# State-space scan: the carried state read out without decay, the decay applied to the result in pair rows

### What is the reference?

```python
a_cs = jnp.cumsum(dt_c * a, axis=2)                       # per head and position
xdt = x_c.astype(jnp.float32) * dt_c[..., None]
decay = jnp.exp(jnp.where(mask, seg, -jnp.inf))           # seg[l, s] = a_cs[l] - a_cs[s]
cb = jnp.einsum("bclgn,bcsgn->bcgls", c_c, b_c).astype(jnp.float32)
y_diag = jnp.einsum("bcghls,bcsghp->bclghp", cb[:, :, :, None] * decay, xdt)
decay_to_end = jnp.exp(a_cs[:, :, -1:] - a_cs)
states = jnp.einsum("bclgn,bclgh,bclghp->bcghpn", b_c.astype(jnp.float32), decay_to_end, xdt)
chunk_decay = jnp.exp(a_cs[:, :, -1])
prev = chunk_state_scan(...)                              # the state carried into each chunk
y_off = jnp.einsum("bclgn,bcghpn,bclgh->bclghp", c_c.astype(jnp.float32), prev, jnp.exp(a_cs))
y = y_diag + y_off + x_c.astype(jnp.float32) * d
y = y.reshape(bsz, seqlen, SSD_WIDTH) * jax.nn.silu(z.astype(jnp.float32))
# then an RMS norm over each of the two groups of 512 channels
```

### What was edited?

The carried state is no longer read out with a decayed C for each head. TensorE multiplies the state of two heads at a time (128 columns) with the undecayed C, into `SD_UPD`, a PSUM region that the state update also uses. VectorE multiplies the result by the exponentiated decay rows and adds it to `sd_y`, after the head products. For this the decay rows are also loaded in pair rows (`sd_ea`: on partitions 0 to 63 those of the even heads, on 64 to 127 those of the odd ones, two buffers), by two more broadcast loads in each chunk. `sd_bc` now has one buffer, and its load and the load of `x12` are issued at other points. ScalarE exponentiates `sd_ea` (1024 columns) in place of `sd_bc` (2048), and computes `sd_cd`.

```diff
@@ -1819,10 +1819,10 @@
                 act.dma_start(scratch["xbc2"][k * P:(k + 1) * P, :], xb[:, k, 4:]).then_inc(S("xbc2_stored"), 16)
 
 
-        (sd_bc0, sd_bc1, sd_s, sd_x, sd_z, sd_xdt, sd_xdd, sd_y, sd_sq, sd_prev, sd_bt, sd_cb, _, sd_rs, sd_dtr,
-         sd_dt, sd_dta, sd_acs, sd_e, sd_t, sd_u, sd_z2, sd_raw, sd_cd, sd_bias, sd_a) = carve(
-            2048, 2048, 2048, 1536, *[1024] * 6, 256, 256, 48, 256, 1024, *[128] * 8, *[16] * 3)
-        sd_bc = [sd_bc0, sd_bc1]
+        (sd_bc, sd_ea0, sd_ea1, sd_s, sd_x, sd_z, sd_xdt, sd_xdd, sd_y, sd_sq, sd_prev, sd_bt, sd_cb, _, sd_rs, sd_dtr,
+         sd_dt, sd_dta, sd_acs, sd_e, sd_t, sd_u, sd_z2, sd_raw, sd_cd0, sd_cd1, sd_bias, sd_a) = carve(
+            2048, 1024, 1024, 2048, 1536, *[1024] * 6, 256, 256, 48, 256, 1024, *[128] * 8, *[16] * 4)
+        sd_ea, sd_cd = [sd_ea0, sd_ea1], [sd_cd0, sd_cd1]
         h16 = lambda ap: ap.rearrange("p (h c) -> p h c", h=SSD_HEADS)
         g2 = lambda ap: ap.rearrange("p (g h c) -> p g h c", g=2, c=P)
         x12 = sd_x.rearrange("p (k c) -> p k c", k=NXB)
@@ -1836,8 +1836,11 @@
                 sp.dma_start(dst, src).then_inc(S("mixer_consts"), 16)
 
         def bc_load(sp, c):
-            rows = scratch["acs"][:, c * CH:(c + 1) * CH].unsqueeze(0).to_broadcast([P, SSD_HEADS, CH])
-            sp.dma_start(h16(sd_bc[c % 2]), rows).then_inc(S(f"ssd_bc_in{c % 2}"), 16)
+            rows = scratch["acs"][:, c * CH:(c + 1) * CH]
+            sp.dma_start(h16(sd_bc), rows.unsqueeze(0).to_broadcast([P, SSD_HEADS, CH])).then_inc(S("ssd_bc_in0"), 16)
+            for e in range(2):
+                sp.dma_start(k8(sd_ea[c % 2])[e * SSD_HD:(e + 1) * SSD_HD], rows.rearrange("(k e) c -> e k c", e=2)[e].unsqueeze(0)
+                             .to_broadcast([SSD_HD, KT, CH])).then_inc(S("ssd_bc_in1"), 16)
 
         def ssd_rows_act(act):
             t0 = plan.p["dt"]["t0"]
@@ -1910,16 +1913,16 @@
             for c in range(NCH):
                 if c:
                     sp.wait_ge(S("ssd_ce"), c)
+                    sp.wait_ge(S("mx_y"), c)
                 sp.dma_start(x12, chunk_at("xbc2", c, 0, NXB)).then_inc(S("mx_in"), 16)
                 if c == 0:
-                    bc_load(sp, 1)
                     wait_stored(sp, "z")
                 else:
-                    if c + 1 < NCH:
-                        sp.wait_ge(S("mx_y"), c)
-                        bc_load(sp, c + 1)
                     sp.wait_ge(S("ssd_gated"), c)
                 sp.dma_start(k8(sd_z), chunk_at("z", c)).then_inc(S("mx_side_in"), 16)
+                if c + 1 < NCH:
+                    sp.wait_ge(S("ssd_ea"), c + 1)
+                    bc_load(sp, c + 1)
                 for m in (2 * c + 2, 2 * c + 3):
                     if m < 16:
                         load_tile(sp, "qkv", m // 2, m % 2)
@@ -1930,14 +1933,14 @@
 
             def segments(c):
                 acs = sd_acs[:, c * SSD_HEADS:(c + 1) * SSD_HEADS].unsqueeze(2).to_broadcast([P, SSD_HEADS, P])
-                dve.wait_ge(S(f"ssd_bc_in{c % 2}"), 16 * (c // 2 + 1))
-                nc.vector.tensor_tensor(h16(sd_s), h16(sd_bc[c % 2]), acs, ALU.subtract)
+                dve.wait_ge(S("ssd_bc_in0"), 16 * (c + 1))
+                nc.vector.tensor_tensor(h16(sd_s), h16(sd_bc), acs, ALU.subtract)
                 dve.drain()
                 nc.vector.tensor_scalar(sd_s, sd_s, 0.0, None, ALU.min).then_inc(S("ssd_seg"), 1)
             segments(0)
             for c in range(NCH):
                 dt = sd_dt[:, c * SSD_HEADS:(c + 1) * SSD_HEADS].unsqueeze(2).to_broadcast([P, SSD_HEADS, SSD_HD])
-                ea = sd_bc[c % 2]
+                ea = sd_ea[c % 2]
                 dve.wait_ge(S("mx_turned"), c + 1)
                 nc.vector.tensor_tensor(h16(sd_xdt), h16(PP[0][:, :]), dt, ALU.mult)
                 nc.vector.tensor_tensor(sd_cb.rearrange("p (g c) -> p g c", g=2), SD_CB.rearrange("p (g c) -> p g c", g=2),
@@ -1949,23 +1952,23 @@
                 dve.drain()
                 nc.vector.tensor_tensor(g2(sd_s), g2(sd_s), sd_cb.rearrange("p (g c) -> p g c", g=2).unsqueeze(2)
                                         .to_broadcast([P, 2, 8, P]), ALU.mult).then_inc(S("mx_s_ready"), 1)
-                dve.wait_ge(S("ssd_ea"), c + 1)
-                nc.vector.tensor_copy(sd_cd, h16(ea)[:, :, CH - 1])
-                dve.drain()
-                nc.vector.tensor_tensor(g2(ea), g2(ea), x12[:, XBC_C:XBC_C + 2, :].unsqueeze(2).to_broadcast([P, 2, 8, P]), ALU.mult)
                 if c:
                     dve.wait_ge(S("mx_stored"), 16 * c)
                 nc.vector.tensor_tensor(k8(sd_y), x12[:, 0:KT, :], col("d_skip").unsqueeze(2).to_broadcast([P, KT, CH]), ALU.mult)\
                     .then_inc(S("ssd_ce"), 1)
                 dve.drain()
                 dve.wait_ge(S("mx_y"), c + 1)
+                dve.wait_ge(S("ssd_ea"), c + 1)
+                nc.vector.tensor_tensor(ea, ea, SD_UPD, ALU.mult).then_inc(S("ssd_carried"), 1)
                 nc.vector.tensor_tensor(sd_y, sd_y, PP[0][:, :], ALU.add)
+                dve.drain()
+                nc.vector.tensor_tensor(sd_y, sd_y, ea, ALU.add)
                 dve.drain()
                 dve.wait_ge(S("mx_side_in"), 16 * (c + 1))
                 nc.vector.tensor_tensor(sd_y, sd_y, sd_z, ALU.mult).then_inc(S("ssd_gated"), 1)
                 if c + 1 < NCH:
                     segments(c + 1)
-                nc.vector.tensor_tensor(h16(sd_prev), h16(sd_prev), sd_cd.unsqueeze(2).to_broadcast([P, SSD_HEADS, SSD_HD]), ALU.mult)
+                nc.vector.tensor_tensor(h16(sd_prev), h16(sd_prev), sd_cd[c % 2].unsqueeze(2).to_broadcast([P, SSD_HEADS, SSD_HD]), ALU.mult)
                 dve.drain()
                 dve.wait_ge(S("mx_update"), c + 1)
                 nc.vector.tensor_tensor(sd_prev, sd_prev, SD_UPD, ALU.add).then_inc(S("ssd_state"), 1)
@@ -1982,7 +1985,9 @@
             def decays(c):
                 act.wait_ge(S("ssd_seg"), c + 1)
                 nc.scalar.activation(sd_s, sd_s, ACT.Exp).then_inc(S("ssd_dec"), 1)
-                nc.scalar.activation(sd_bc[c % 2], sd_bc[c % 2], ACT.Exp).then_inc(S("ssd_ea"), 1)
+                act.wait_ge(S("ssd_bc_in1"), 32 * (c + 1))
+                nc.scalar.activation(sd_ea[c % 2], sd_ea[c % 2], ACT.Exp)
+                nc.scalar.activation(sd_cd[c % 2], h16(sd_bc)[:, :, CH - 1], ACT.Exp).then_inc(S("ssd_ea"), 1)
             decays(0)
             for c in range(NCH):
                 act.wait_ge(S("mx_turned"), c + 1)
@@ -2029,11 +2034,14 @@
                 pe.wait_ge(S("ssd_ce"), c + 1)
                 for h in range(SSD_HEADS):
                     o = PP[0][(h % 2) * 64:(h % 2) * 64 + 64, (h // 2) * P:(h // 2 + 1) * P]
-                    nc.tensor.matmul(o, sd_xdt[:, h * 64:(h + 1) * 64], h16(sd_s)[:, h, :], start=True, stop=False)
-                    mm = nc.tensor.matmul(o, sd_prev[:, h * 64:(h + 1) * 64], h16(sd_bc[c % 2])[:, h, :], start=False, stop=True)
+                    nc.tensor.matmul(o, sd_xdt[:, h * 64:(h + 1) * 64], h16(sd_s)[:, h, :], start=True, stop=True)
+                for k in range(KT):
+                    mm = nc.tensor.matmul(SD_UPD[:, k * P:(k + 1) * P], sd_prev[:, k * P:(k + 1) * P], x12[:, XBC_C + k // 4, :],
+                                          start=True, stop=True)
                 mm.then_inc(S("mx_y"), 1)
                 b(0)
                 pe.wait_ge(S("ssd_bt"), c + 1)
+                pe.wait_ge(S("ssd_carried"), c + 1)
                 for g in range(2):
                     mm = nc.tensor.matmul(SD_UPD[:, g * HALF:(g + 1) * HALF], sd_bt[:, g * P:(g + 1) * P],
                                           sd_xdd[:, g * HALF:(g + 1) * HALF], start=True, stop=True)
```

### Where does the old version spend its time?

The page is one execution under the profiler, slowest core; times in us unless marked ns, Lnnn a source line. Parts: engine busy times, 40 slices in busy tenths (PEclk is TensorE's granted clock), DMA queues, the critical chain, the costliest instruction groups (busy, mean ns, idle before and its releaser), DMA issues.

```text
span 3993.6 us, 44208 instructions
## 1 busy us (share of the span) xinstructions
PE 3712.4 (93%) x17330; PEld 3013.5 (75%) x17330; DVE 2166.8 (54%) x2115; ACT 892.8 (22%) x995; POOL 1141.6 (29%) x505
## 2 busy tenths in 40 slices
PE   7778999998999999998999999988999799989996
PEld 5677787887787887776788888866688688867875
DVE  7688451265743663444421221354289988866534
ACT  3334221121122332201210000112322122224221
POOL 0000443343243222223343443422122121123432
PEclk9888999999999999999999999988999899999998
DMA  3223313352134554533111111103334355654311
GB/s 126 65 72 109 111 48 110 101 163 63 37 121 140 159 154 120 153 102 105 42 50 46 52 47 48 42 27 108 132 118 141 111 157 173 170 203 147 100 52 53
DMA packets 536657, 407.18 MB, mean 102 GB/s; under 512 B 33192, under 2 KB 496424, under 8 KB 536512
## 3 DMA queue, kind: packets, MB, share of 16 engines
q1 hardware_dynamic: 476112, 289.74, 26.0%
q10 hardware_dynamic: 60400, 115.46, 7.7%
HBM read 286.81 MB, written 115.97 MB: 101 GB/s over the span
## 4 chain that ended last, share of the span: by engine, by line
PE 77%; DVE 13%; DVEq 3%; ACT 2%; DMA 2%; issue 1%; SPq 1%; ACTq 0%; POOL 0%; POOLq 0%
PE proj_ps L443 64%; DVE WORK L1112 5%; DVE Hlo L604 1%; DVE AUX L687 1%; ACT stage L471 1%; PE mix_ps L1295 1%; PE mix_ps L2131 1%; PE mix_ps L2130 1%; PE mix_ps L708 1%; DVE Hlo L606 1%; PE mix_ps L1442 1%; DVEq L685 1%; DVEq L550 1%; PE proj_ps L2601 1%; PE mix_ps L2609 1%
## 5 line engine op out<-in xcount | busy, mean ns | idle before, releaser
L443 PE MATMUL proj_ps<-Hhi,w_hi 128*128 128x512 f32 x4144 | 1329.8, 402 | 121.8 <-DVE Hlo L604 67.4
L443 PE MATMUL proj_ps<-Hlo,w_hi 128*128 128x512 f32 x4144 | 1291.7, 393 | 0.0
L443 PE MATMUL proj_ps<-Hhi,w_lo 128*128 128x512 f32 x4144 | 1288.9, 392 | 0.0
L411 POOL TENSOR_TENSOR w_hi<-w_raw,zero_col 128x1024 fp32r<-128x1024 f32 (+2 forms) x225 | 425.4, 1891 | 2219.8 <-PE proj_ps L443 1671.6
L443 PEld LDWEIGHTS proj_ps<-Hhi,w_hi 128*128 128x128 f32 x4144 | 773.8, 190 | 323.4 <-issue 89.3
L443 PEld LDWEIGHTS proj_ps<-Hlo,w_hi 128*128 128x128 f32 x4144 | 786.9, 190 | 168.6
L443 PEld LDWEIGHTS proj_ps<-Hhi,w_lo 128*128 128x128 f32 x4144 | 785.5, 190 | 168.4
L414 POOL TENSOR_TENSOR w_lo<-w_raw,w_hi 128x1024 fp32r<-128x1024 f32 (+2 forms) x225 | 578.7, 2572 | 32.0
L1112 DVE SCALAR_TENSOR_TENSOR WORK<-WORK,param_cols 128x1024 f32<-128x1024 f32 x240 | 368.5, 1535 | 19.9 <-issue 1.3
L401 POOL TENSOR_TENSOR w_lo<-w_raw,w_hi 128x1024 fp32r<-128x1024 f32 x48 | 135.2, 2818 | 559.4 <-ACT w_hi L395 559.4
L528 DVE TENSOR_TENSOR XT<-XT,proj_ps 128x1024 f32<-128x1024 f32 (+1 forms) x64 | 78.0, 1219 | 333.2 <-PE proj_ps L443 333.2
(11 more groups left out here) (419 smaller groups left out, 3632.6 us busy)
## 6 DMA issues: line engine op xcount, KB each, us to landing
w_raw<-in_w_in SPq DMA_DIRECT2D x101, 512.0 KB, 4.5
w_raw<-in_sgu_w_in SPq DMA_DIRECT2D x24, 512.0 KB, 3.8
w_raw<-in_w_out SPq DMA_DIRECT2D x24, 512.0 KB, 4.3
w_raw<-in_w_gate SPq DMA_DIRECT2D x22, 512.0 KB, 3.8
w_raw<-in_w_up SPq DMA_DIRECT2D x22, 512.0 KB, 3.8
w_raw<-in_s_w_in SPq DMA_DIRECT2D x16, 512.0 KB, 4.7
WORK<-mid_acs SPq DMA_DIRECT2D x8, 1024.0 KB, 16.7
mid_qkv<-stage ACTq DMA_DIRECT2D x16, 512.0 KB, 5.1
```

The costliest lines, as they stand in the source:

```text
L411: nc.gpsimd.tensor_tensor(whi[slot][:, 0:kt, :], w, zero_col[:, 0:1].unsqueeze(2).to_broadcast([P, kt, P]), ALU.add)
L443: mm = nc.tensor.matmul(ps[:, h * HALF:(h + 1) * HALF], a[slot][:, k, :], b[:, k, h * HALF:(h + 1) * HALF], start=(k == 0 and n == 0), sto ...
```

### What were the times without the change?

| | |
|---|---|
| median of 3 runs | 4000.04 us (3996.32 to 4002.11) |
| profiled execution: own time, span | 3995.31 us, 3993.6 us |
| granted TensorE clock, mean | 0.961 of full |
| PE busy | 3712.4 us (93%) |
| DVE busy | 2166.8 us (54%) |
| ACT busy | 892.8 us (22%) |
| POOL busy | 1141.6 us (29%) |
| chain that ended last, by engine | PE 77%, DVE 13%, DVEq 3%, ACT 2%, DMA 2% |
| the scan | about 1262 to 1509 us of the span |

### What was predicted before the run?

The prediction took TensorE to bound the kernel in the scan's steady state. Minus 2 us for the first chunk, plus 3 for late loads and zero in the rest gave 4002 us, range 3996 to 4022.

### Faster or slower?

Change in run time: +2.6%.

The changed kernel took 4100.48 us in the median (4100.14 to 4101.46), against 3999.9 us before, a ratio of 1.0256 with a 95% interval of 1.0244 to 1.0269. It is slower by about 100 us.

What follows compares the result with a forecast made beforehand.

Steps and rivals of the forecast that it cites:

- TensorE gains nothing from eight full products in place of sixteen half-wide ones: Each steady chunk on TensorE: 1.85 us of products go, 1.78 us come in, a balance under 0.1 us.
- the two VectorE passes behind the products are hidden: VectorE after the head products: two passes of 1.2 us delay L2047's square about 2.5 us, with roughly 1.3 us left.
- the second use of the PSUM region makes no wait: SD_UPD in each chunk: read out by 1371.6, before TensorE wants it at 1373.2.
- the price lies in SP's queue of loads: Load queue: broadcast of 13 to 16 us issued some 14 us later, 512 KB more behind it (6.6 us), then x12.
- It fits, by about 2 us: Load of x12 behind all broadcasts: lands near 1413, while its transposes start at 1415.8.
- zero in the rest: Chunks of the scan other than the first and those with late loads: no change in time.
- Plus 3 for late loads: First two chunks: a likely stall of 1 to 4 us from late loads, entered in the sum as plus 3.
- a late `x12` would be the danger in six chunks if the pair broadcasts ran at half rate: Slower case: half-partition broadcasts at half rate bring x12 about 4 us late in six chunks, near 4026 us.

### Why was the prediction wrong?

The forecast was 4002 us, with a range up to 4022 us; the measured time was 4100.48 us.

The main cause: VectorE waits for the store of the previous chunk's result, because that result has one buffer, and the store now lands 25.1 us after its issue in place of 6.4. It lands late because the broadcast of decay rows, now issued 2.1 us ahead of it, is served first, and the added pair rows and the weight tiles then run beside it. A chunk grew from 30.88 us to 48.14; about 2 us of that is TensorE's clock, granted at half behind the wait. With two buffers for the result, all loads where they are, the kernel took 4016.95 us against 3997.51 for the kernel before: the wait, with the clock that fell in it, is worth about 81 of the 100 us.

Before, little time stood between the landing of the store and the write that must wait for it. The issue of the store, the write (VectorE, L1958) and the median from issue to landing:

```profile
1386.40 0.45 ACTq L1999 DMA_DIRECT2D mid_ssd<-WORK  x1
```

```profile
1395.29 1.22 DVE L1958 TENSOR_TENSOR WORK<-WORK,param_cols 128x1024 f32<-128x1024 f32 x1
```

```profile
mid_ssd<-WORK ACTq DMA_DIRECT2D x8, 512.0 KB, 6.4
```

Point by point:

- That TensorE gains nothing from eight full products in place of sixteen half-wide ones (half of the 3.69 us a chunk before; under 0.1 us of balance): right to within 0.2 us at the full clock, where the products took 3.88 us. The last chunk of the changed kernel, which no broadcast disturbs, took 30.83 us against 30.88, and with the broadcast loaded as before and no pair rows the new computation took 3995.51 us, ratio 0.9998.
- That the two VectorE passes behind the products are hidden, and that the second use of the PSUM region makes no wait: right, by the same run.
- That the price lies in SP's queue of loads, where slow broadcasts are issued some 14 us later with more of them behind: right about when the broadcast is issued, but the queue that paid was the other one. The issue came 13.8 us behind the products (1374.15 to 1387.96), where before it was issued right at their end.
- "It fits, by about 2 us", and "zero in the rest", the term for the steady chunks: here it failed. That term measured about 17 us in each of five chunks. The sum checked only the load of `x12`, which is in the same queue as the broadcasts, and took the other queue for undisturbed. It left out the stores altogether, and with them the one wait of VectorE on a transfer, that for `sd_y`. Before, the store was issued at 1386.4 and landed after 6.4 us, near 1392.8, while VectorE wanted the buffer at 1395.3, the start of that write in the timeline. Only 2.5 us lay between them, and 0.9 us more between the end of the write and the products that need it (1396.51 and 1397.41). The wait showed in no list, since it was always over in time. The removed VectorE pass of 2.29 us even brings the write forward by as much: with the broadcast loaded as before, VectorE already waited 1.8 us for the store, and 1.5 us were left before TensorE.
- A row of before could have warned of it: the last two stores of `z`, issued around the broadcasts ahead of the scan, took 13.2 us in the median, against 5.1 for the stores of `qkv` of the same 512 KB inside it.
- "Plus 3 for late loads": the first two chunks, where a stall of 1 to 4 us was expected, had waits of TensorE for `x12` of 7.5 and 5.1 us. This term was too small as well, but it is not what made the loss.
- That a late `x12` would be the danger in six chunks if the pair broadcasts ran at half rate, for 4026 us: a real term. Alone on the engines, in the run with pair rows loaded early (1388 to 1393 us), they moved at 48 GB/s with the engines 91% busy, against about 80 GB/s of the broadcast to all partitions. With the store's wait gone the late `x12` is what remains: 12.4 us of TensorE's wait in six chunks, part of a loss of 19 us. Whether the rate or the place in the queue makes it late was not tried. In the later chunks of the changed kernel it is covered, since the chunks are long enough for the queue to run empty before `x12` is issued: it lands after 5.2 us.

What the four runs give together: the late single-buffered broadcast without pair rows cost 60 us, early broadcasts with pair rows cost 68 us, both changes together 100 us. The parts don't add up to the whole, since both push the same store. How long a store takes when a broadcast is ahead of it is measured; why the broadcast holds it up was not tried, and that cause stays open.

### What carries over to other kernels?

When a transfer is moved, list every transfer that will be in flight beside it, those of the other queues too, and for each the time at which its landing is next wanted. A wait that is over in time shows in no list of waits: read its distance from the issue, the landing and the start of the instruction it holds. Here a spare of 2.5 us stood between a tuned kernel and 17 us a chunk, and a second buffer for the stored tile took most of that away.

### What did the runs show of the hardware?

A broadcast load of the same 8 KB of DRAM to 128 partitions (1 MB written, in rows of 512 bytes) moved at about 80 GB/s with the DMA engines 40% busy (1390 to 1400 us of the changed kernel), where the load of `x12`, in rows of 512 bytes too, reached 340 GB/s. Broadcasts to 64 partitions moved at 48 GB/s, with the engines 91% busy (1388 to 1393 us of the run with early pair rows).

In the changed kernel, stores issued on the other queue 1.7 and 2.1 us behind the broadcast moved no packet for 11 us. Without the pair rows it was the same: a store issued at 1411.19 us, 1.9 us behind the broadcast, and no packet of its queue to 1421 us. Once both queues moved, from 1404 to 1412 us of the changed kernel, they moved 919 and 941 packets. The Trainium skill says, in "DMA: Bandwidth & Descriptors", section "Queues, rings and completion order", that each DMA engine serves in turn the queues it has work for, a packet at a time. From 1404 to 1412 us the trace agrees; elsewhere the counts are less even (1521 against 749 from 1397 to 1401 us of the run with early pair rows). By the same rule the stores had no work on the engines in the 11 us before. No run here shows what kept it away.

The granted clock of TensorE was 1.00 of full over a steady chunk before (1370.27 to 1401.15 us). In the changed kernel, after TensorE had been idle for 13.3 us, it was 0.50 from 1368.24 to 1371.92 us, 0.91 to 1374.1 us and 1.00 to 1390 us.

In five chunks of the run with early pair rows and two of the run without pair rows, VectorE's pass after the wait took 2.92 to 2.94 us in place of 1.23 us in the changed kernel, for the same instruction. In both runs it began there within 0.06 us behind a GpSimd weight split that had waited for a weight tile; the two lines of the pair-row run, from its timelines of VectorE and GpSimd:

```profile
1403.73 2.94 DVE L1961 TENSOR_TENSOR WORK<-WORK,param_cols 128x1024 f32<-128x1024 f32 x1 [10.04 <-DMA mid_ssd<-WORK]
```

```profile
1403.69 1.89 POOL L411 TENSOR_TENSOR w_hi<-w_raw,zero_col 128x1024 fp32r<-128x1024 f32 x1 [13.45 <-DMA w_raw<-in_w_in]
```

That adds 1.7 us to each such chunk. GpSimd's instruction was first by 0.04 us and ended at 1405.58; VectorE's ended 1.09 us after that. The Trainium skill says, in "SBUF — State Buffer", section "SBUF: two separate sides", that an exclusive lock on a shared pair of ports goes to whichever of the two starts first, for its whole instruction, where the one of VectorE has two SBUF inputs and that of GpSimd reads SBUF. The trace agrees, with these 2.94 us. The run without pair rows shows the other order too: there VectorE began at 1387.73 us and took its usual 1.23 us, and GpSimd's split, begun 0.02 us later, took 2.95 us in place of 1.89. No run was made to test it by itself.
